# Compressing key and value blocks with the blocks as the stationary operand

## What was changed

The weights of the compression are loaded 256 hidden units wide, four tiles of 128 rows to a chunk, and become the moving operand; the blocks of all four groups, 128 columns at a stride of eight, are the stationary one. The result has blocks on partitions, so it is copied out and transposed back in two pieces before the bias and the GELU. The second half of every block is a second copy of the blocks, shifted by eight columns, that a DMA makes (`blocks_twice`); the positions sit in the last column of a group. The second query's projection moves between the key side and the value side, and the first scores among the value side's chunks. Constants of chunk and tile numbers, the indexing of a query pair and names of arguments are left out of this diff.

```diff
-C_KV, C_Q0, C_CMP, C_Q1, C_LRU, C_MIX, C_WO, C_GU, C_DN, C_B2 = np.cumsum(
-    [0, 12, 1, 8, 7, 32, 16, 8, 44, 24]).tolist()
+C_KV, C_Q0, C_CK, C_Q1, C_CV, C_Q2, C_LRU, C_MIX, C_WO, C_GU, C_DN, C_B2 = np.cumsum(
+    [0, 12, 1, 4, 1, 4, 6, 32, 16, 8, 44, 24]).tolist()
...
+        E2v = place([2, GROUPS * T // 2], F32R, base)
         qraw0 = place([T], F32, base + 4 * T * 4)
+        qd0 = [place([2, T], F32R, base + at * T * 4) for at in (5, 8)]
+        hraw = place([2, HID], F32, base + 7 * T * 4)
+        hidr = place([2, 2, 2, P], F32R, base + 10 * T * 4)
...
+        E2k = pl(2, GROUPS * T // 2, dt=F32R)
+        Et = pl(2, T, dt=F32R)
+        E1 = [pl(2, GROUPS * T // 2, dt=F32R) for kv in range(2)]
+        E2 = [E2k, E2v]
...
+        def hidden_bank(kv, m):
+            return (psT[:, 1, 2 * P:4 * P], psT[:, 2, 0:2 * P])[kv][:, m * P:(m + 1) * P]
...
+            def blocks_twice(kv):
+
+                sp.wait_ge(e_act.sem, e_act.at(2 * kv + 1))
+                sp.wait_ge(e_dve.sem, e_dve.at(2 * kv + 1))
+                here = hi_f(E1[kv][:, :, :]).rearrange("p h (g t) -> p (h g) t", g=GROUPS)
+                there = hi_f(E2[kv][:, :, :]).rearrange("p h (g t) -> p (h g) t", g=GROUPS)
+                sp.dma_start(there[:, :, 0:T // 2 - 8], here[:, :, 8:T // 2]).then_inc(e_twice, 16)
+
+            for kv in range(2):
+                stage(C_KV + 4 + 4 * kv, 4, lambda i, s: halves(kv * (2 * GROUPS * HD) + D + (2 + s // 2) * GROUPS * HD + s % 2 * HD, 2 * HD),
+                      dst=to_half)
+                blocks_twice(kv)
...
-            query_load(0)
+            def wide_rows(slot, b):
+                return slot.rearrange("p k n -> p (k n)").rearrange("p (k n) -> p k n", n=HID)[:, b:b + 2, :]
+
             for kv, name in enumerate(("cmp_w1_k", "cmp_w1_v")):
-                w1 = a[name][0].rearrange("l d f -> (l d) f")
+                query_load(kv)
+                w1 = a[name][0].rearrange("l d f -> (l d) f").rearrange("(k p) n -> p k n", p=P)
                 for s in range(4):
-                    half = w1[(s % 2) * D:(s % 2 + 1) * D, :]
-                    c = C_CMP + 4 * kv + s
-                    load(c, c % RAW, col_tile(half, KT, (s // 2) * P))
+                    c = compression_chunk(kv, s)
+                    load(c, c % RAW, [(b, b + 2, w1[:, 4 * s + b:4 * s + b + 2, :]) for b in (0, 2)], wide_rows)
...
-            blocks(query_sums)
-            pe.wait_ge(drained.sem, drained.at(T_CMP + 1))
+            ahead()
+            compress(0, 0)
+            query_sums(0)
+            for s in range(1, 4):
+                compress(0, s)
+            query(1, range(KT))
+            hidden_transposes(0)
+            compress(1, 0)
             scores(0, (0, 1))
-            query(1, range(4))
-            compressed()
-            query(1, range(4, KT))
+            compress(1, 1)
             scores(0, (2, 3))
+            compress(1, 2)
+            second_layer(0)
+            compress(1, 3)
             compressed_norm()
+            query_sums(1)
+            hidden_transposes(1)
             scores(1, (0, 1))
-            query_sums(1)
+            second_layer(1)
             scores(1, (2, 3))
...
-            def blocks(query_sums):
+            def ahead():
 
                 v_transposes(2)
                 v_transposes(3)
                 gate_transposes()
                 pe.wait_ge(e_act.sem, e_act.at(3))
                 pe.wait_ge(e_dve.sem, e_dve.at(3))
-                pe.wait_ge(cg_dve.sem, cg_dve.at(0, "gates"))
-                for kv, bank in enumerate((psS, psT)):
-                    if kv:
-                        pe.wait_ge(vt_dve.sem, vt_dve.at(3))
-                        pe.wait_ge(cg_act.sem, cg_act.at(0))
-                    for s in range(4):
-                        m, half = s // 2, s % 2
-                        c = C_CMP + 4 * kv + s
-                        chunk(c, c, bank[:, m, 0:160].rearrange("p (g n) -> p g n", n=32),
-                              lambda h, kt: E[:, kv, h, :, half * KT + kt:half * KT + kt + 249:8],
-                              first=half == 0, last=half == 1)
-                        if kv == 0 and s == 0:
-                            query_sums(0)
-
-            def compressed():
-
-                pe.wait_ge(drained.sem, drained.at(T_CMP + 3))
-                for kt in range(2):
-                    i = three(psT[:, 2, 0:P], lambda h: w2[:, 0, h, kt, :], lambda h: hidr[:, 0, h, kt, :], kt == 0, kt == 1)
-                for g in range(GROUPS):
+                pe.wait_ge(e_twice, 32)
+                pe.wait_ge(po_dve.sem, po_dve.at(0))
+
+            def compress(kv, s):
+
+                if s == 0:
+                    pe.wait_ge(vt_dve.sem, vt_dve.at(2 + kv))
+                c = compression_chunk(kv, s)
+                pe.wait_ge(w_lo.sem, w_lo.at(c))
+                w = half(c % SPLIT)
+                for k in range(4):
+                    kt = 4 * s + k
+                    e = (E1, E2)[kt // KT][kv]
+                    i = three(psT[:, (2, 0)[kv], 0:HID], lambda h: e[:, h, kt % KT::8], lambda h: w[:, h, k * HID:(k + 1) * HID],
+                              kt == 0, kt == 15)
+                i.then_inc(used.sem, 1)
+
+            def hidden_transposes(kv):
+
+                pe.wait_ge(hr_dve.sem, hr_dve.at(kv))
+                pe.wait_ge(cg_act.sem, cg_act.at(0))
+                for m in range(2):
+                    i = nc.tensor.transpose(hidden_bank(kv, m), hraw[:, kv, m * P:(m + 1) * P], ident)
+                i.then_inc(ht_pe.sem, 1)
...
+            def second_layer(kv):
+
+                pe.wait_ge(drained.sem, drained.at(T_CMP + 2 * kv + 1))
+                if kv == 0:
                     for kt in range(2):
-                        i = three(psT[0:32, 2, 256 + g * HD:256 + (g + 1) * HD],
-                                  lambda h: hidr[:, 1, h, kt, 32 * g:32 * g + 32],
-                                  lambda h: w2[:, 1, h, kt, 0:HD], kt == 0, kt == 1)
+                        i = three(psT[:, 1, 0:P], lambda h: w2[:, 0, h, kt, :], lambda h: hidr[:, 0, h, kt, :], kt == 0, kt == 1)
+                else:
+                    for g in range(GROUPS):
+                        for kt in range(2):
+                            i = three(psT[0:32, 0, 256 + g * HD:256 + (g + 1) * HD],
+                                      lambda h: hidr[:, 1, h, kt, 32 * g:32 * g + 32],
+                                      lambda h: w2[:, 1, h, kt, 0:HD], kt == 0, kt == 1)
                 i.then_inc(kv_pe.sem, 1)
...
+            def positions():
+
+                dve.wait_ge(e_twice, 32)
+                last = slice(T // 2 - 8, T // 2)
+                for kv in range(2):
+                    v.memset(hi_f(E2[kv][:, :, :]).rearrange("p h (g t) -> p h g t", g=GROUPS)[:, :, 1:, last], 0.0).then_inc(po_dve.sem, 1)
                 for kv, name in enumerate(("posk", "posv")):
-                    link(v.tensor_copy(E[:, kv, 0, GROUPS, 0:16], par[:, PAR[name]]))
-                    link(v.tensor_tensor(E[:, kv, 1, GROUPS, 0:16], par[:, PAR[name]], hi_f(E[:, kv, 0, GROUPS, 0:16]), ALU.subtract))
+                    for b, e in enumerate((E1[kv], E2[kv])):
+                        src = par[:, PAR[name].start + 8 * b:PAR[name].start + 8 * b + 8]
+                        v.tensor_copy(e[:, 0, last], src).then_inc(po_dve.sem, 1)
+                        dve.wait_ge(po_dve.sem, po_dve.at(0, f"hi_{'kv'[kv]}{b + 1}"))
+                        v.tensor_tensor(e[:, 1, last], src, hi_f(e[:, 0, last]), ALU.subtract).then_inc(po_dve.sem, 1)
...
             def hidden_bias(n):
                 kv, m = n // 2, n % 2
-                dve.wait_ge(used.sem, used.at(C_CMP + 2 * n + 1))
-                bank = (psS, psT)[kv]
-                v.tensor_tensor(bcol[:, n:n + 1], bank[:, m, P:P + 1], pcol("b1v" if kv else "b1k", m), ALU.add).then_inc(ch_dve.sem, 1)
+                dve.wait_ge(ht_pe.sem, ht_pe.at(kv))
+                v.tensor_tensor(bcol[:, n:n + 1], hidden_bank(kv, m)[:, NBLK:NBLK + 1], pcol("b1v" if kv else "b1k", m), ALU.add).then_inc(ch_dve.sem, 1)
+
+            def hidden_raw(kv):
+
+                dve.wait_ge(used.sem, used.at(compression_chunk(kv, 3)))
+                v.tensor_copy(hraw[:, kv, :], psT[:, (2, 0)[kv], 0:HID]).then_inc(hr_dve.sem, 1)
...
             block_weight_lo(C + 3)
             query_apply(0)
             block_weight_lo(C + 4)
+            hidden_raw(0)
+            block_weight_lo(C + 5)
+            query(1)
             hidden_bias(0)
-            block_weight_lo(C + 5)
             hidden_bias(1)
+            block_weight_lo(C + 6)
             hidden_lo(0)
-            block_weight_lo(C + 6)
             hidden_lo(1)
             block_weight_lo(C + 7)
+            maxima(0, (0, 1))
+            block_weight_lo(C + 8)
+            maxima(0, (2, 3))
+            dve.wait_ge(kv_pe.sem, kv_pe.at(0, "k"))
```

(149 more changed lines are left out.)

2 lines of the change are left out of this document (removed).

## The program it belongs to

```python
D_MODEL, SEQ, N_HEADS, HEAD_DIM, N_KV = 1024, 512, 16, 64, 4
CMP_BLOCK, CMP_STRIDE, CMP_HIDDEN = 32, 16, 256

def _compress(kv, pos, w1, b1, w2, b2):
    B, T, G, D = kv.shape
    chunks = kv.reshape(B, T // CMP_STRIDE, CMP_STRIDE, G, D)
    blocks = jnp.concatenate([chunks[:, :-1], chunks[:, 1:]], axis=2) + pos[None, None, :, None, :]
    hid = jax.nn.gelu(jnp.einsum('bnlgd,ldf->bngf', blocks, w1) + b1)
    return jnp.einsum('bngf,fd->bngd', hid, w2) + b2

# in _layer: proj = rmsnorm(x) @ w_in; q, kv, gates and more are cut from proj
k_cmp = _rmsnorm(_compress(kv[:, :, 0], cmp_pos_k, cmp_w1_k, ...), k_norm_g[0])
v_cmp = _compress(kv[:, :, 1], cmp_pos_v, cmp_w1_v, ...)
attn = _nsa(q, k_cmp, v_cmp, k_slc, kv[:, :, 3], k_win, kv[:, :, 5], nsa_g)
```

## The kernel as it stood

| | us |
|---|---|
| Time, median of 3 runs (lowest to highest) | 2630.08 (2628.51 to 2638.46) |
| The profiled execution's own time | 2626.19 |
| Its span in the profile | 2624.4 |
| TensorE matmuls busy in the span | 2554.3 (97%) |
| TensorE weight loads busy | 2163.9 (82%) |
| VectorE busy | 1205.7 (46%) |
| ScalarE busy | 834.4 (32%) |
| GpSimd busy | 1159.7 (44%) |
| DMA, share of 16 engines by queue q1 | 29.1% |

### Profiler output for the unedited kernel

How to read it: one execution, slowest core, us unless ns; L and a number is a source line. 1 busy time by engine, 2 the same in 40 slices (tenths; PEclk the granted TensorE clock), 3 DMA queues, 4 the chain that set the end, 5 groups by cost and what they waited for, 6 DMA issues and landing times.

```text
span 2624.4 us, 37992 instructions
## 1 busy us (share of the span) xinstructions
PE 2554.3 (97%) x13039; PEld 2163.9 (82%) x13039; DVE 1205.7 (46%) x2269; ACT 834.4 (32%) x1473; POOL 1159.7 (44%) x586
## 2 busy tenths in 40 slices
PE   7989999999999999999999999999999999999998
PEld 6788887887888887899888788887899888888877
DVE  6457666664432221277775422211577765322211
ACT  4446565764221110144444211100244443211101
POOL 4325430000287778800000777788400002877786
PEclk9989989999999999999999999999999999999999
DMA  6321113333233333322223233333322222333332
GB/s 145 89 42 33 33 33 89 89 89 88 87 96 96 96 94 94 99 72 76 69 82 91 81 96 96 96 94 90 94 80 73 66 84 80 96 96 96 94 94 76
DMA packets 424204, 220.84 MB, mean 84 GB/s; under 512 B 59472, under 2 KB 422284, under 8 KB 424076
## 3 DMA queue, kind: packets, MB, share of 16 engines
q1 hardware_dynamic: 421116, 215.99, 29.1%
q10 hardware_dynamic: 2960, 3.22, 0.4%
HBM read 212.86 MB, written 2.10 MB: 82 GB/s over the span
## 4 chain that ended last, share of the span: by engine, by line
PE 87%; DVE 7%; ACT 3%; issue 2%; POOL 1%; DMA 0%; DVEq 0%; ACTq 0%; POOLq 0%
PE psA L1018 46%; PE psB L1041 12%; PE psA L1041 10%; PE psA L1261 5%; PE psB L1261 5%; PE psO L931 3%; PE psB L912 1%; PE psB L888 1%; PE psB L1018 1%; POOL b L717 1%; DVE b L1936 1%; DVE b L1598 1%; DVE b L2084 0%; ACT b L2388 0%; POOL b L715 0%
## 5 line engine op out<-in xcount | busy, mean ns | idle before, releaser
L1018 PE MATMUL psA<-b,b 128*128 128x512 f32 x5616 | 1288.6, 391 | 14.4 <-POOL b L717 10.6
L1018 PEld LDWEIGHTS psA<-b,b 128*128 128x128 f32 x5616 | 1052.5, 188 | 248.5 <-POOL b L717 19.7
L715 POOL TENSOR_TENSOR b<-b,b 128x1024 fp32r<-128x1024 f32 x239 | 454.4, 1901 | 1226.5 <-PE psA L1018 1037.1
L717 POOL TENSOR_TENSOR b<-b,b 128x1024 fp32r<-128x1024 f32 x239 | 592.5, 2479 | 18.7
L1041 PE MATMUL psB<-b,b 128*128 128x512 f32 (+4 forms) x1530 | 342.8, 382 | 4.5 <-DVE b L1820 4.5
L1041 PEld LDWEIGHTS psB<-b,b 128*128 128x128 f32 (+2 forms) x1530 | 275.7, 187 | 63.8 <-DVE b L1820 4.9
L1041 PE MATMUL psA<-b,b 128*128 128x512 f32 x1356 | 325.0, 394 | 0.0
L1400 DVE SCALAR_TENSOR_TENSOR b<-psA,b 128x512 f32<-128x512 f32 x152 | 104.7, 691 | 461.5 <-PE psA L1018 456.6
L1041 PEld LDWEIGHTS psA<-b,b 128*128 128x128 f32 x1356 | 252.3, 188 | 54.4 <-issue 1.0
L1411 DVE TENSOR_TENSOR b<-b,psA 128x512 f32 x48 | 33.0, 688 | 347.8 <-PE psA L1018 347.8
L2270 ACT ACTIVATE b<-b,b (+1 forms) x56 | 40.5, 724 | 453.3 <-DVE b L1411 446.8
(11 more groups left out here) (271 smaller groups left out, 2255.0 us busy)
## 6 DMA issues: line engine op xcount, KB each, us to landing
b<-in_w_in SPq DMA_DIRECT2D x296, 256.0 KB, 3.0
b<-in_w_ffn_in SPq DMA_DIRECT2D x176, 256.0 KB, 3.1
b<-in_w_ffn_out SPq DMA_DIRECT2D x64, 256.0 KB, 2.9
b<-in_w_out SPq DMA_DIRECT2D x48, 256.0 KB, 3.0
b<-in_w_gate SPq DMA_DIRECT2D x44, 256.0 KB, 3.1
b<-in_w_up SPq DMA_DIRECT2D x44, 256.0 KB, 3.2
b<-in_w_down SPq DMA_DIRECT2D x32, 256.0 KB, 2.9
b<-in_w_ffn_out SPq DMA_DIRECT2D x32, 192.0 KB, 2.5
```

What stands on the lines that cost most here:

```text
L715: nc.gpsimd.tensor_tensor(w[:, 0], wraw[:, s], ones[:, 0:1].broadcast_to([P, KT * P]), ALU.mult).then_inc(w_hi.sem, 1)
L717: nc.gpsimd.tensor_tensor(w[:, 1], wraw[:, s], hi_f(w[:, 0]), ALU.subtract).then_inc(w_lo.sem, 1)
L1018: i = mm(dst, w[:, wh, kt, :], rhs(xh, kt), start=first and kt == 0 and n == 0, stop=last and kt == kts - 1 and n == 2)
```

## Timing with the edit

The edit hardly moved the run time (-0.36%).

The changed kernel takes 2621.62 us, the median of 7 runs (2620.06 to 2625.02), against 2630.90 us (2628.51 to 2638.46, 7 runs) before: a ratio of 0.9964 with a 95% interval of 0.995 to 0.9978. It is faster, by 9.3 us or 0.36%: inside the forecast range but in its upper half, and within the 0.5% that the forecast gave 0.29, not beyond it, which had 0.66.

A forecast was written before the change was run, and what follows sets the result against it. TensorE was taken to bound the kernel almost everywhere (97% busy). Chunks of 23 us plus a run-up of 15 make 38 us for 54.8, some 17 less, giving 2613 us, range 2602 to 2625 with 8 chances in 10.

The forecast's parts named there:

- the 0.5% that the forecast gave 0.29: Whole kernel: time within 0.5% of before, chance 0.29; faster by over 0.5% had 0.66, slower 0.05.
- TensorE time leaves the compression, and most of it reaches the end: Before attention: TensorE bounds the kernel, 97% busy, so time saved there should reach the end; compression 35.6 to about 13 us.
- the 17 that were forecast: Compression and run-up to the first attention unit: 38 us instead of 54.8, some 17 us less.
- The size of a new matmul: Compression: 96 matmuls with 256 moving columns at 129 ns each, 12.4 us; stride of eight on the stationary operand costs little.
- strongest way to the other side: Strided stationary loads twice as long, new chain bare behind the last chunk, low clock in full TensorE work: 2645 us together.
- The nine chunks in 20 to 24 us, paced by the weights' split and loading: Compression with second query: split ring at least 2.0 us a chunk, loading 2.7 us, so nine chunks need 20 to 24 us.
- the limit that the forecast saw: Weight loading in the compression: 196 GB/s, or 2.7 us for a 512 KB chunk, with some loaded ahead.
- The forecast's 38 us up to the first unit: Compression and run-up to the first attention unit: 23 us plus 15 us, in place of 54.8 us.
- The run-up of about 15 us behind the last chunk: Before the first attention unit: 19.2 us loses query product and much squares wait, gains a transposition stage: about 15 us.
- The low clock: counted in the old compression, and its absence in the new one taken for granted: Compression: old matmuls 207 ns in 20 us at clock 0.53, 146 at full clock; new ones put at 129 ns.
- its worst case: Whole kernel: slow strided loads, bare chain behind the last chunk and low clock in full TensorE work give 2645 us.

## Review

### Why the prediction was right in direction and too large in size

**TensorE time leaves the compression, and most of it reaches the end: right, and the main cause.** The 192 compression matmuls with 160 moving columns became 96 with 256, and their busy time fell from 34.3 to 25.1 us. From the first query's product to the first attention unit the kernel took 51.20 us instead of 61.49, and the kernel as a whole 2621.6 instead of 2630.9 us: 9.3 us of the 17 that were forecast. With the old order of the second query and the first scores put back around the new compression, that stretch was 53.29 us and the kernel took 2624.9 us: some 8.2 of the 10.3 us come with the new compression and about 2 with the order.

Two thirds of the drop in busy time are the clock, not the count of matmuls. The last 96 matmuls of the old compression ran at a granted clock of 0.53 and took 209 ns each, against 146 at full clock, 6 us in all; at 146 ns all 192 would have taken 28.0 us. So by this estimate the swap with its slow loads took only 2.9 of the 9.2 us out by itself, and the rest is a low clock that the new compression did not meet. How much of the path those 6 us were worth is not shown.

**The size of a new matmul: wrong, the step that failed.** The forecast took 129 ns for a matmul with 256 moving columns from layer 2 and expected the blocks' stride of eight to cost little as stationary operand, so 12.4 us in all. The 36 matmuls behind the first chunk took 8.55 us, 238 ns each. The loads of the stationary operand took 338 ns at the stride of eight and 192 ns with the blocks read contiguously, all else equal. Then the matmuls were busy for 14.6 us instead of 25.1 and stepped by the forecast's 129 ns (a chunk's twelve took 1.70 us; less the last one's 0.28 that is eleven steps), and the first unit began at 149.5 and, in a second profile, 151.1 us. In the changed kernel it began at 156.4. The forecast had named loads twice as slow as its strongest way to the other side, and gave them no place in its sum; they were 1.8 times as slow. Over all runs the slow loads cost 3.5 us of the kernel's mean time (1.3 to 5.7).

The Trainium skill, page "SBUF — State Buffer", section "Door 1: The DMA port swizzle (why `[64,N]` ≈ `[32,N]`)", says that SBUF has lines of 16 bytes, that accesses within a line go at full bandwidth, with at least two of them needed in it, and that each step to a new line costs, so that float32 may stride by up to four. The runs agree: 197 ns for a load at 8 bytes, 192 at 4, 338 at 32. No run here lies between 8 and 32 bytes.

**The nine chunks in 20 to 24 us, paced by the weights' split and loading: wrong, and hidden by the run-up.** The forecast let the query product, its sums and the first scores fit into that time. In the changed kernel the chunks, with the second query among them, took 33.0 us (113.9 to 146.9), with TensorE busy nearly throughout: the strided matmuls were the slower side. With contiguous blocks they still took 27.1 us (112.9 to 140.0), with waits of 1.4 us for a weight's low part and 2.5 us for a score's maximum. Loading was not the limit that the forecast saw: from 125 to 130 us that kernel moved 252 GB/s, where the forecast allowed 196. The forecast's 38 us up to the first unit, which put it at 148.8 us (from the old compression's start at 110.8), come close to the contiguous kernel's 149.5 only because a run-up forecast too long made up for chunks forecast too short. That is luck. Of the 10.5 us of work that the contiguous blocks saved, 5.9 us shortened the path, and 4.2 us in a second pair of profiles.

**The run-up of about 15 us behind the last chunk: wrong, on the cautious side.** It took 9.5 us (146.9 to 156.4). The second query's squares and the first scores were done among the chunks: with the old order put back behind the new compression it was 19.3 us (137.9 to 157.2), with the 5.9 us wait for the squares in it. The new transpositions, bias and GELU took 2.2 us (148.0 to 150.2). Part of the gain went into new waits: 2.0 us ahead of the first chunk, for the bank of a value transposition, and 4.7 us ahead of the first unit. TensorE's waits came to 7.9 us in the stretch, against 7.3 before.

**The low clock: counted in the old compression, and its absence in the new one taken for granted.** The forecast's 35.6 us for the old compression held its 20 us at a clock of 0.53, and its 129 ns for a new matmul was a full-clock figure; a low clock elsewhere stood only in its worst case. It gave no reason why the new compression should escape, so what this brought, up to 6 us of busy time, is luck. It came, though: in both profiles with the old compression (the kernel before and the same with its moving blocks contiguous) the clock was low for some 20 us of it, and in none of six with a new one, where it was low only briefly (0.66 from 115 to 120 us in the changed kernel). What makes the difference is not shown.

Attention moved the other way. It took 256.8 us in the kernel before and 261.1 in the one with its moving blocks contiguous, against 261.7 and 263.3 in two profiles of the changed kernel, 266.5 in the old order, and 265.5, 265.9 and 266.5 with stationary blocks contiguous or at a stride of two. All six with the new compression lie above the two with the old, which fits low clock moving from the compression into attention; with two profiles of the old one it is not settled.

Nor is all of the 9.3 us free of the clock over the whole run. The mean granted clock was 0.981 in 31 runs of the kernel before and 0.985 in 14 of the changed one. At an equal mean clock the gap is smaller but stays: about 8 us at 0.984 (2628.1 to 2629.6 us in 3 runs, against 2620.4 to 2621.6 in 4) and 2.3 us at 0.987 (2622.5 in one run, against a mean of 2620.2 in 3).

### What to carry to other kernels

Before swapping the operands of a matmul, look at how each lies in memory: a stride of 32 bytes on the stationary side made a load 338 instead of 192 ns, and ate 4 to 6 us, up to the first attention unit, of a gain that the count of matmuls alone promises. Lay the blocks out so that the stationary columns are neighbours, or keep their distance at 8 bytes. The kernels measured here only read wrong columns that way; what it costs to lay the blocks out so was not measured. Of the work removed, credit only what the weight splits and the dependent chain do not take back: here 5.9 of 10.5 us, and 4.2 of 9.4 in a second pair. And where a profile shows a stage at the low clock, sum it at both levels: here 6 us of the 9.2 us of busy time that left the compression were the clock.

### What the runs showed of the hardware

A load of 128 x 128 float32 as stationary operand took 192 ns contiguous, 197 ns at 8 bytes and 338 ns at 32 bytes between columns; a stride of 32 bytes on the moving side, 5 x 32 columns, cost less, 146 against 118 ns a matmul at full clock, and nothing at the low clock (209 ns, with its first 1.1 us still at full clock, and 216 ns).

The granted clock fell to its lower level, 1.2 of 2.4 GHz, at several places. One is around the start of attention: in the changed kernel it fell at 153.3 us, inside a TensorE wait of 4.7 us, and was full again at 160.2 us, with TensorE at work from 156.4; the 20 us from 156.4 had 0.73. The Trainium skill, page "TensorE: Matmul & The Clock Gate", section "What's actually happening", says that an idle engine is brought to 1.2 GHz and that activity releases it; the fall inside this wait agrees.

The other is the old compression. There the clock was low from 127.4 to 147.8 us with TensorE busy for all of it. It had fallen 1.1 us after the end of a 1.0 us wait; with the moving blocks contiguous it fell inside a 2.3 us wait at the same place, and stayed low until 148 us although TensorE worked from 125.1. A short wait thus stood ahead of each of these falls, but not every wait brought one: with stationary blocks contiguous, waits of 1.4 and 2.5 us (ending at 121.3 and 135.5 us) left the clock at 1.00, and in a second profile of the same kernel it fell at 137.6 us, 2 us after the second of them. Why it stayed low for 20 us under full work was not found.
